# Second out pass in token order 0,4,1,5,2,3,6,7, with the first weight sums made during that pass

## The edit

The second out pass takes the tiles in the order 0,4,1,5,2,3,6,7 instead of 0,1,4,2,5,3,6,7. The operands of products 7 and 5 share one interleaved buffer, so that each late tile's 8 KB lies over the `h` of its partner alone. The last quarter of that buffer (over tile 3) holds the first four weight sums until tile 7 needs it; GpSimd may make them when tile 3 has been multiplied, instead of after all tiles. GpSimd's list, ScalarE's order of the last operands and the waits that guard the shared room change with it. TensorE's own order of products is as before.

```diff
@@ -217,14 +217,12 @@
         xn2 = sb("xn2", o_a, [2, D])
 
         HOP = [4, 2, 4, P]
-        h_p7 = sb("h_p7", o_h, HOP, F32R)
-        h_p5 = sb("h_p5", o_h + 16 * KIB, HOP, F32R)
+        h_p75 = sb("h_p75", o_h, [4, 2, 2, 4, P], F32R)
         h_p64 = sb("h_p64", o_h + 32 * KIB, [4, 2, 2, 4, P], F32R)
         h_p1 = sb("h_p1", o_q, HOP, F32R)
         h_p2 = sb("h_p2", o_w, HOP, F32R)
         h_p3 = sb("h_p3", o_z, HOP, F32R)
-        f_p7 = sb("f_p7", o_h, HOP)
-        f_p5 = sb("f_p5", o_h + 16 * KIB, HOP)
+        f_p75 = sb("f_p75", o_h, [4, 2, 2, 4, P])
         f_p64 = sb("f_p64", o_h + 32 * KIB, [4, 2, 2, 4, P])
         f_p1 = sb("f_p1", o_q, HOP)
         f_p2 = sb("f_p2", o_w, HOP)
@@ -596,7 +594,7 @@
         SPLITS = (1, 5, 7, 2, 6, 3, 4)
         SUMS = (5, 6, 7, 3)
         W_UNIT = {1: 12, 2: 13, 3: 11, 4: 0, 5: 9, 6: 8, 7: 10}
-        ROWS2 = (0, 1, 4, 2, 5, 3, 6, 7)
+        ROWS2 = (0, 4, 1, 5, 2, 3, 6, 7)
         A_BANK, B_BANK, C_BANK, FIRST_BANK, GATE_BANK, UP_BANK = 2, 0, 1, 3, 4, 6
 
         def product_done(f, op):
@@ -619,13 +617,17 @@
 
             if op in (4, 6):
                 return h_p64[:, :, 0 if op == 6 else 1, :, :, :]
-            return {1: h_p1, 2: h_p2, 3: h_p3, 5: h_p5, 7: h_p7}[op][:, :, :, :, :]
+            if op in (7, 5):
+                return h_p75[:, :, 0 if op == 7 else 1, :, :, :]
+            return {1: h_p1, 2: h_p2, 3: h_p3}[op][:, :, :, :, :]
 
         def h_full(op, i):
 
             if op in (4, 6):
                 return f_p64[:, i, 0 if op == 6 else 1, 1, :, :]
-            return {1: f_p1, 2: f_p2, 3: f_p3, 5: f_p5, 7: f_p7}[op][:, i, 1, :, :]
+            if op in (7, 5):
+                return f_p75[:, i, 0 if op == 7 else 1, 1, :, :]
+            return {1: f_p1, 2: f_p2, 3: f_p3}[op][:, i, 1, :, :]
 
         def h_hi(op, i):
 
@@ -639,16 +641,20 @@
 
             return f_units[:, W_UNIT[op], 1, :, :]
 
+        def w_sum(f, op):
+
+            return w_full(op) if f else f_p75[:, TH - 1, *{3: (0, 1), 6: (0, 0), 5: (1, 0), 7: (1, 1)}[op], :, :]
+
         def h_of(tt):
 
             return (1, 2) if tt < TH else (7, 3)
 
         H_LATE = (3, 7, 6, 5, 4)
-        HI_ORDER = ([(0, 1), (0, 2), (1, 1), (1, 2)] + [(4, op) for op in H_LATE[:4]] + [(2, 1), (2, 2), (4, 4)]
-                    + [(5, op) for op in H_LATE[:4]] + [(3, 1), (3, 2), (5, 4)]
+        HI_ORDER = ([(0, 1), (0, 2)] + [(4, op) for op in H_LATE[:4]] + [(1, 1), (1, 2), (4, 4)]
+                    + [(5, op) for op in H_LATE[:4]] + [(2, 1), (2, 2), (5, 4), (3, 1), (3, 2)]
                     + [(7, 3), (6, 3)] + [(6, op) for op in H_LATE[1:]] + [(7, op) for op in H_LATE[1:]])
-        LO_ORDER = [(0, 1), (0, 2), (1, 1), (1, 2), (4, 7), (4, 3), (4, 6), (4, 4), (2, 1), (2, 2),
-                    (3, 1), (3, 2), (5, 3), (5, 7), (5, 6), (5, 4)]
+        LO_ORDER = [(0, 1), (0, 2), (4, 7), (4, 3), (4, 6), (1, 1), (1, 2), (4, 4),
+                    (5, 7), (5, 3), (5, 6), (2, 1), (2, 2), (5, 4), (3, 1), (3, 2)]
         LATE_LO = [(7, 3), (6, 3), (6, 6), (7, 6), (6, 7), (7, 7), (6, 4), (7, 4)]
 
         def place(tt):
@@ -704,7 +710,7 @@
         SUM_ORDER = ([(6, g, step) for g in range(DG) for step in range(2)]
                      + [(op, g, 0) for op in (7, 3) for g in range(DG)])
         T_OF = {5: 0, 6: 1, 7: 2, 4: 3}
-        SLOT_FREED = (1, 5, 7, 2)
+        SLOT_FREED = (1, 7, 7, 2)
         SUM_STEPS = 6
 
         def group(op, g):
@@ -1328,20 +1334,20 @@
                 if op == 6:
                     pool.wait_ge(s.up_sum, sum_done(f, 3))
                 full = {1: 0, 2: 1, 4: 3}
-                pool.tensor_tensor(w_op(op)[:, 1, :, :], w_up_raw[f % 2][:, full[op], :, :] if op in full else w_full(op),
+                pool.tensor_tensor(w_op(op)[:, 1, :, :], w_up_raw[f % 2][:, full[op], :, :] if op in full else w_sum(f, op),
                                    w_op(op)[:, 0, :, :].bitcast(F32), ALU.subtract).then_inc(s.up_lo, 1)
 
             def up_sums_first():
 
                 g0, g1, u0, u1 = (w_up_raw[0][:, n, :, :] for n in range(4))
                 pool.wait_ge(s.up_raw_in[0], 32)
-                pool.wait_ge(s.out_mm, 4 * TT)
-                pool.tensor_tensor(w_full(5), u0, u1, ALU.add).then_inc(s.up_sum, 1)
+                pool.wait_ge(s.out_mm, 2 * TT + 2 * place(TH - 1) + 2)
+                pool.tensor_tensor(w_sum(0, 5), u0, u1, ALU.add).then_inc(s.up_sum, 1)
                 pool.wait_ge(s.up_sum, 1)
-                pool.tensor_tensor(w_full(6), w_full(5), g0, ALU.subtract).then_inc(s.up_sum, 1)
-                pool.tensor_tensor(w_full(7), g0, u0, ALU.subtract).then_inc(s.up_sum, 1)
+                pool.tensor_tensor(w_sum(0, 6), w_sum(0, 5), g0, ALU.subtract).then_inc(s.up_sum, 1)
+                pool.tensor_tensor(w_sum(0, 7), g0, u0, ALU.subtract).then_inc(s.up_sum, 1)
                 pool.wait_ge(s.up_sum, 2)
-                pool.tensor_tensor(w_full(3), g1, w_full(6), ALU.subtract).then_inc(s.up_sum, 1)
+                pool.tensor_tensor(w_sum(0, 3), g1, w_sum(0, 6), ALU.subtract).then_inc(s.up_sum, 1)
 
             def multiply(f):
 
@@ -1357,20 +1363,17 @@
                     pool.tensor_tensor(split[slot][:, 1, 0:size, :], full, split[slot][:, 0, 0:size, :].bitcast(F32),
                                        ALU.subtract).then_inc(s.down_lo_first, 1)
 
-            for tt, op in LO_ORDER[:4]:
+            for tt, op in LO_ORDER[:8]:
                 h_lo(tt, op)
             up_lo(0, 1)
             up_lo(0, 2)
-            for tt, op in LO_ORDER[4:14]:
+            for tt, op in LO_ORDER[8:14]:
                 h_lo(tt, op)
             up_sums_first()
-            up_lo(0, 3)
-            h_lo(5, 6)
-            up_lo(0, 6)
-            up_lo(0, 5)
-            up_lo(0, 7)
-            h_lo(5, 4)
-            up_lo(0, 4)
+            for tt, op in LO_ORDER[14:]:
+                h_lo(tt, op)
+            for op in PRODUCTS_FIRST[2:]:
+                up_lo(0, op)
             for f in range(1, FT):
                 up_lo(f, SPLITS[0])
                 if f >= 2:
@@ -1849,6 +1852,8 @@
                     full = turned[:, 4:8, :] if op == 5 else h_full(op, i)
                 if op == 6 or op == 4:
                     wait(s.norm_lo, norm2_low(i, 1 if op == 6 else 2))
+                if tt == TT - 1 and op in (7, 5):
+                    wait(s.up_lo, split_done(0, 6 if op == 7 else 5))
                 act.activation(h_hi(op, i), full, ACT.Copy).then_inc(s.norm_hi, 1)
 
             def norm2_late(tt):
@@ -1874,8 +1879,10 @@
                         wait(s.norm_turned, T2 + TT)
                 else:
                     wait(s.up_sum, sum_done(f, op))
+                    if f == 0:
+                        wait(s.out_mm, 4 * TT)
                 full = {1: 0, 2: 1, 4: 3}
-                act.activation(w_op(op)[:, 0, :, :], w_up_raw[f % 2][:, full[op], :, :] if op in full else w_full(op),
+                act.activation(w_op(op)[:, 0, :, :], w_up_raw[f % 2][:, full[op], :, :] if op in full else w_sum(f, op),
                                ACT.Copy).then_inc(s.up_hi, 1)
 
             def norm2_square(n):
@@ -1908,9 +1915,12 @@
             for n in range(1, TT):
                 norm2_square(n)
                 before = ROWS2[n - 1]
+                if n == TT - 1:
+                    norm2_scale(n)
                 if before >= TH:
                     norm2_late(before)
-                norm2_scale(n)
+                if n < TT - 1:
+                    norm2_scale(n)
                 late = [ROWS2[n - 2]] if n >= 2 and ROWS2[n - 2] >= TH else []
                 for tt in late:
                     for op in H_LATE[:4]:
@@ -1922,19 +1932,21 @@
                 if n == 3:
                     up_top(0, 1)
                     up_top(0, 2)
+            up_top(0, 3)
             keep_p1(0)
             norm2_late(TT - 1)
             h_top(TT - 1, 3)
-            for op in H_LATE[:4]:
+            for op in H_LATE[:2]:
                 h_top(TT - 2, op)
-            up_top(0, 3)
+            up_top(0, 6)
+            for op in H_LATE[2:4]:
+                h_top(TT - 2, op)
+            up_top(0, 5)
             h_top(TT - 2, 4)
             h_top(TT - 1, 7)
+            up_top(0, 7)
             h_top(TT - 1, 6)
-            up_top(0, 6)
             h_top(TT - 1, 5)
-            up_top(0, 5)
-            up_top(0, 7)
             h_top(TT - 1, 4)
             up_top(0, 4)
 
@@ -2567,6 +2579,8 @@
                 first, second = turned[:, 0:4, :], turned[:, 4:8, :]
                 dve.wait_ge(s.norm_hf, norm2_hf(place(tt) + 1))
                 dve.wait_ge(s.norm_late, 4 * (i + 1))
+                if tt == TT - 1:
+                    dve.wait_ge(s.up_lo, split_done(0, 3))
                 dve.tensor_tensor(h_full(7, i), h11(i), first, ALU.subtract).then_inc(s.h_sum, 1)
                 dve.tensor_tensor(second, first, h_raw(1, i), ALU.subtract).then_inc(s.h_sum, 1)
```

(2 more changed lines are left out.)

## The program it belongs to

```python
y = jnp.concatenate([ya, yb], axis=-1) @ w_out[i]
x = x + gt1 * y
h = rmsnorm(x, norm2_w[i]) * (1.0 + sc2) + sh2
gate, up = jnp.split(causal_dwconv(h @ w_up[i], conv_ff_w[i]), 2, axis=-1)
x = x + gt2 * ((jax.nn.silu(gate) * up) @ w_down[i])
```

## Where the time went without the edit

| what | value |
|---|---|
| median of three runs | 1272.0 us (1270.59 to 1273.2) |
| the profiled execution's own time | 1271.7 us |
| its span in the trace | 1269.9 us |
| TensorE (PE) busy | 1212.2 us, 95% of the span |
| VectorE (DVE) busy | 771.8 us, 61% |
| ScalarE (ACT) busy | 608.8 us, 48% |
| GpSimd (POOL) busy | 621.4 us, 49% |
| mean granted TensorE clock | 0.983 of full speed |

### One profiled run, no edit

One profiled execution on the slowest core, in us unless ns is written; L12 is line 12 of the kernel. 1 busy time (PEld: TensorE's weight loads), 2 busy tenths in 40 slices (PEclk: granted clock), 3 DMA queues, 4 the chain that ended last, 5 costly groups with the idle time before them and its releaser, 6 DMA issues.

```text
span 1269.9 us, 16023 instructions
## 1 busy us (share of the span) xinstructions
PE 1212.2 (95%) x5878; PEld 1008.4 (79%) x5878; DVE 771.8 (61%) x979; ACT 608.8 (48%) x852; POOL 621.4 (49%) x429
## 2 busy tenths in 40 slices
PE   5899999999998899999799999999999999999996
PEld 4678888888886799688678888888888888888885
DVE  3546326254278455356887866666666655756787
ACT  6344716446372666616744434434434444444433
POOL 2029777668971456212675766666666666000000
PEclk8899999999999899999999999999999999999999
DMA  9714333515631413010443543534553548868633
GB/s 314 204 34 116 100 85 99 132 50 133 168 83 34 166 25 123 19 33 2 171 144 117 166 146 114 156 120 140 156 158 93 164 163 304 287 233 293 204 133 133
DMA packets 177422, 174.91 MB, mean 138 GB/s; under 512 B 15999, under 2 KB 142284, under 8 KB 175692
## 3 DMA queue, kind: packets, MB, share of 16 engines
q1 hardware_dynamic: 176992, 173.90, 44.3%
q10 hardware_dynamic: 364, 0.14, 0.0%
HBM read 139.90 MB, written 34.12 MB: 137 GB/s over the span
## 4 chain that ended last, share of the span: by engine, by line
PE 66%; POOL 14%; issue 7%; DVE 5%; ACT 2%; DMA 1%; POOLq 0%; SPq 0%; ACTq 0%; DVEq 0%
PE ps L2852 19%; PE ps L2854 19%; PE ps L2853 19%; POOL ada_raw L1171 4%; POOL ada_raw L1174 3%; PE ps L3112 3%; POOL w_split L1154 3%; POOL ada_raw L1176 2%; DVE sub_tmp L2250 1%; DVE inv_lanes L2254 1%; POOL ada_sum L1180 1%; PE ps L3142 1%; PE ps L3247 1%; PE ps L3248 1%; PE ps L3225 1%
## 5 line engine op out<-in xcount | busy, mean ns | idle before, releaser
L2852 PE MATMUL ps<-h_p,w_units 128*128 128x512 f32 x616 | 240.8, 391 | 5.8 <-POOL w_units L1331 4.1
L2854 PE MATMUL ps<-h_p,w_units 128*128 128x512 f32 x616 | 240.4, 390 | 0.0
L2853 PE MATMUL ps<-h_p,w_units 128*128 128x512 f32 x616 | 240.3, 390 | 0.0
L2852 PE MATMUL ps<-h,w_split 128*128 128x512 f32 x448 | 179.6, 401 | 2.7 <-DVE h L2110 2.7
L2853 PE MATMUL ps<-h,w_split 128*128 128x512 f32 x448 | 177.3, 396 | 0.0
L2854 PE MATMUL ps<-h,w_split 128*128 128x512 f32 x448 | 176.9, 395 | 0.0
L1331 POOL TENSOR_TENSOR w_units<-f_units,w_units 128x512 fp32r<-128x512 f32 x88 | 121.9, 1397 | 96.4 <-ACT w_units L1878 42.9
L2852 PEld LDWEIGHTS ps<-h_p,w_units 128*128 128x128 f32 x616 | 115.9, 188 | 32.1 <-issue 6.8
L2854 PEld LDWEIGHTS ps<-h_p,w_units 128*128 128x128 f32 x616 | 116.0, 188 | 24.3
L2853 PEld LDWEIGHTS ps<-h_p,w_units 128*128 128x128 f32 x616 | 115.9, 188 | 23.8
L1878 ACT ACTIVATE w_units<-f_units 128x512 fp32r<-128x512 f32 x88 | 55.2, 628 | 152.4 <-DVE f_units L2630 87.3
(11 more groups left out here) (386 smaller groups left out, 2345.9 us busy)
## 6 DMA issues: line engine op xcount, KB each, us to landing
w_up_raw<-in_w_up_dram SPq DMA_DIRECT2D x44, 512.0 KB, 6.9
ada_raw<-in_ada_w_dram SPq DMA_DIRECT2D x32, 512.0 KB, 4.1
w_raw<-in_w_in_dram SPq DMA_DIRECT2D x28, 512.0 KB, 5.6
a_raw<-act_dram SPq DMA_DIRECT2D x25, 512.0 KB, 5.9
t_raw<-in_w_down_dram SPq DMA_DIRECT2D x22, 512.0 KB, 5.3
act_dram<-cg SPq DMA_DIRECT2D x22, 512.0 KB, 2.9
t_dram<-t_out SPq DMA_DIRECT2D x11, 1024.0 KB, 5.2
b_raw<-t_dram SPq DMA_DIRECT2D x20, 512.0 KB, 6.3
```

Of the source, the lines that this page charges most:

```text
L2852: pe.matmul(dst, a_hi, b_hi, start=(first and n == 0), stop=False, skip_group_check=onto)
L2853: pe.matmul(dst, a_hi, b_lo, start=False, stop=False, skip_group_check=onto)
L2854: mm = pe.matmul(dst, a_lo, b_hi, start=False, stop=(last and n == len(pairs) - 1), skip_group_check=onto)
```

## On the chip

New time over old: 1.0052, so slower.

Over 13 runs the changed kernel's median is 1279.1 us, against 1273.48 us for the kernel before on the same chips. The ratio of the two is given as 1.0052 (95% interval 1.0041 to 1.0063), that is 6.6 us slower (1272.0 x 0.0052); the quotient of these two medians alone is 1.0044, or 5.6 us. The ratio is formed from the fast runs, so that one run of the kernel before at 3966.89 us is not in it. The forecast was 4.2 us slower.

The account below looks back on a forecast made before the run. TensorE bounds the stretch, later paced by the last tile's operands: product 6 2.5 us later than 637.00, plus 1.9 us for slow product 1, likeliest +4.2 us, 1276.2 us, range 1272.6 to 1279.6.

Parts of the forecast that it names:

- its last two terms: From the last tile's turn to product 6: operands put product 6 at 639.5; half-speed product 1 added 1.9 us, making 641.3.
- Product 1 behind the sums: Product 1 on TensorE waits for tile 3's low half, done at 625.5 behind GpSimd's sums; it starts some 5 us late.
- both turn waits of 1.8 us: Second out pass: the two TensorE waits before late tiles' turns stay, one place earlier; turn of place 6 still near 619.4.
- The slow stretches: TensorE after pauses: product 1 loses the 1.9 us that product 3 lost; a second slow stretch would add as much again.
- The last tile's operands: Modulation, sums, fifth low halves and product 6's low halves set the pace; product 6 at 639.5, or 641.3 with slow product 1.
- The other side: Tile 3's low half comes in time; 3.65 us wait and 1.9 us slow clock vanish: about 1267 us; chance of faster 0.10.

## Looking back

### Why the forecast had the direction right and the size too small

**The step that failed.** The way to the loss was forecast as it came; its last two terms were too small. The forecast put nothing into its point for a slow product 6, which cost 2.1 us, and it had product 6 start 21.9 us after the turn of place 6 (the seventh tile of the pass), where it took 23.16 us.

**The main cause.** The last token tile's operands decide when TensorE gets on: in the kernel before, product 6 starts 12.7 us after the last tile's turn (624.26 to 637.00), in the changed one 12.4 us (629.59 to 641.99). The change moved GpSimd's weight sums ahead of tile 3's low halves. Product 1 needs those, so it waited 4.60 us; the last turn stands behind product 1 on TensorE and came 5.8 us late (10.76 against 4.96 us after the turn of place 6). So product 6 came 5.5 us late, and after a pause of 4.59 us it ran near half clock, which cost another 2.1 us. That is the loss of 7.6 us in the trace, from the turn of place 6 to product 6 of the second weight tile (40.87 us instead of 33.30), after which both kernels take the same 617.3 us; by the ratio of the times, 1.0052, it is 6.6 us. With the last turn put ahead of product 1, and GpSimd's list left as the change has it, the ratio fell to 1.0006 (0.9995 to 1.0018), though TensorE still waited 3.5 us there: the late turn is the main cause, not the wait as such. The one trace of that run gives 4.9 of the 7.6 us back. With the old token order kept and only GpSimd's list turned round, the ratio was 1.0032: the new token order is not needed for the loss.

**Product 1 behind the sums: right.** The forecast saw that tile 3's low half stands behind the sums and behind six other low halves, and put product 1 at 625.5, 5.1 us after the end of the turn before it. It came at 624.46 with a 4.60 us wait. It also had both turn waits of 1.8 us stay; they did (1.79 and 1.83 us), and the pass stayed 46.6 us long up to the turn of place 6.

**The slow stretches: one counted, two paid.** The forecast took 1.9 us for product 1 at the half clock into its point and left the second stretch as a thing that might add as much again. Both came, with a granted clock of 0.51 and 0.55, and product 6's cost 2.1 us (17.71 us instead of 15.60 from its start to product 6 of the second weight tile). This is the larger term that was mis-sized. By the forecast's own terms product 3 came soon and product 6 late, so a pause lay between them, and the slow stretch behind it belonged in the point. With matmuls of no use in both pauses the two products took 2.9 and 2.7 us at a granted clock of 1.00, and the same stretch of the trace was 4.2 us shorter; by the times it was 2.7 us.

**The last tile's operands: 1.3 us short.** The forecast put product 6 21.9 us after the turn of place 6 (641.3 - 619.4); it took 23.16. From product 1 to product 6 it was 1.7 us short (15.8 us forecast, 17.5 measured). Luck hid 0.5 us of that: the forecast took the sums at 5.6 us, as in the kernel before, and they took 5.1 (623.15 - 618.08), so product 1 came sooner than forecast. The forecast gave no rows for the steps of the last tile, so which of them it had too short stays open; the trace shows two that cost time. The first is new with the change and was not named: tile 7's fifth low half waits 0.91 us for GpSimd's low half of weight 7, because the shared room still holds that weight's sum (the wait on `split_done(0, 7)` in the diff). In the kernel before (first two rows) VectorE made both fifth low halves and went on without a wait; the last two rows are the changed kernel's:

```profile
633.33 1.28 DVE L2584 TENSOR_TENSOR h_p<-ps,h_p 128x512 fp32r<-128x512 f32 x2
...
635.12 1.78 DVE L2594 TENSOR_TENSOR h_p<-f_p,h_p 128x512 fp32r<-128x512 f32 x1
...
638.93 0.69 DVE L2600 TENSOR_TENSOR h_p<-ps,h_p 128x512 fp32r<-128x512 f32 x1 [0.91 <-POOL w_units L1337]
...
640.13 1.75 DVE L2610 TENSOR_TENSOR h_p<-f_p,h_p 128x512 fp32r<-128x512 f32 x1
```

No run took this wait away by itself. The second step is the low half right before product 6: beside GpSimd's it took 1.75 us in the changed kernel (1.78 in the kernel before), and the same form took 0.68 us in the changed kernel while GpSimd stood idle (mean ns of one behind the bar):

```profile
L2610 DVE TENSOR_TENSOR h_p<-f_p,h_p 128x512 fp32r<-128x512 f32 x1 | 0.7, 684 | 0.0
```

A sum that took it at 684 ns would be 1.1 us short. The Trainium skill ("SBUF — State Buffer", section "Who interferes with whom") says that a VectorE instruction with two SBUF inputs contends with a GpSimd instruction that reads SBUF. This trace agrees, with 1.75 us against 0.68 us for that form, and with GpSimd's low half at 1.71 us (3.42 for two) instead of 1.28.

**The other side's price was wrong.** The forecast's strongest rival to itself was that tile 3's low half comes in time and that the wait the change aims at, with the slow product behind it, vanishes: 3.65 + 1.9 us, about 1267 us. Two runs show that this could not be won. With the kernel before left as it was, and product 3 made to read weights that were ready (its block of the result left out), the ratio was 1.0011 (0.9998 to 1.0024). Product 3 came sooner, product 6 at 17.69 us after the turn of place 6, as before (17.70). With three places in the changed kernel's lists undone (tile 3's low halves ahead of the sums again, tile 7's scaling behind tile 6's modulation, weight 3's high half behind tile 7's first operand) tile 3's low half did come in time, and the ratio was 1.0015 (1.0002 to 1.0029). The last tile's operands release product 6, and the wait for the sums lay in their shadow. So the change had next to nothing to win, and its lists made the binding chain longer.

**What the first repair missed.** With tile 3's low halves back ahead of the sums, the ratio was still 1.0036, where up to 1.003 had been expected. The last turn was then early (4.19 us), but ScalarE's list had weight 3's high half ahead of tile 7's modulation and stood 1.75 us for the sums; and the scaling of tile 7, put ahead of the modulation of tile 6, had VectorE begin tile 6's sums at 5.6 us after the turn of place 6 instead of 3.7. With these two places undone as well, product 6 was back at 17.77 us and the ratio at 1.0015 (1.0002 to 1.0029). What is left of the loss fits the half clock after the 4.03 us pause that the sooner product 3 leaves before product 6; it was not tried with that pause filled.

### What to carry to other kernels

Before a wait is removed, look for what the next instruction but one needs: here the wait of 3.65 us ran beside a chain that let product 6 start at 637.0 and no sooner, and without the wait nothing was won. Work that is made early on an engine that takes its list in order still pushes everything behind it; first look which entry behind it feeds the chain that sets the end, and keep that one ahead. When a sum says that an engine's work moves but the next start does not, it also says that there is a pause, and a slow clock after it belongs in the forecast, as a term of its own.

### What the runs showed of the hardware that was not expected

Shorter pauses too were followed by the half clock, and not always. In the run with product 3's wait for its weights removed, TensorE paused for 2.31 us before product 3 and 1.98 us before product 6, and the granted clock over the two products was 0.59 and 0.58. In the run with three list places undone a pause of 2.12 us before product 3 was followed by a product at full speed (granted clock 1.00, matmuls 0.23 us apart). Busy time by stretch in the run with that wait removed, products 3 and 6 (columns: PE, PEld, DVE, ACT, POOL, granted clock, DMA):

```profile
630.90:635.10 4.20, 4.20 (x12) 3.30 (x12) 4.13 (x8) 3.50 (x7) 3.73 (x4) 0.59 0.35 150
637.40:641.50 4.10, 4.05 (x11) 3.23 (x12) 3.31 (x2) 0.00 (x0) 4.10 (x3) 0.58 1.03 420
```

So a pause on TensorE that costs no time itself can still cost time in the products behind it, from 1.4 us (three list places undone, 16.99 against 15.60 us from product 6 to product 6 of the second weight tile) over 2.1 us (the changed kernel) to 2.9 us (tile 3's low halves back ahead of the sums, 18.46 us), and which pause does so could not be told from its length in these traces.
